# A hybrid encoder trunk on eight cores: transposed input maps, paired up tiles, and another order of the mixer's parameters

### What is the reference?

```python
def s5_mixer(u, ...):
    lam_bar = jnp.exp(lam * step)
    b_bar = ((lam_bar - 1.0) / lam)[:, :, None] * b
    bu = jnp.einsum('blgh,gph->blgp', ug, b_bar)
    _, states = lax.associative_scan(_ssm_combine, (a, bu), axis=1)
    y = jnp.einsum('blgp,ghp->blgh', states, c).real.reshape(bsz, seq_len, D_MODEL)
    y = y + d_skip.astype(f32) * u32
    g = jax.nn.gelu(y).astype(u.dtype)
    val, gate = jnp.split(g @ w_glu, 2, axis=-1)
    return val * jax.nn.sigmoid(gate)

def conv_ffn(h, w_up, conv_w, w_down):
    up = h @ w_up                                  # (tokens, 2 * 2816)
    up = lax.conv_general_dilated(up, conv_w..., padding=[(CONV_WIDTH - 1, 0)], ...)
    gate, val = jnp.split(up, 2, axis=-1)
    return (jax.nn.silu(gate) * val) @ w_down
```

### What was edited?

Three things are changed. The input maps' three parts are transposed one by one and copied as three, and their sums are formed by accumulating in the additions. All 44 up tiles are doubled; a gate tile and its value tile lie in two neighbouring banks and are copied and added as one; six accumulator banks stand where five were. The mixer's parameters come in another order on ScalarE and VectorE, and the sum of the two parts of c0 is made by TensorE and copied by ScalarE.

```diff
-        ACC = (0, 1, 2, 4, 5)
+        ACC = (0, 1, 4, 5, 6, 7)
...
-        doubled = lambda a: a < A_UP or A_DN <= a < A_K or A_UP <= a < A_DN and (a - A_UP) % 2 == 1
+        doubled = lambda a: a < A_K
...
+        up_bank = lambda m: ACC[(A_UP + 2 * m) % NACC]
+        up_pair = lambda m, start: ps[:, up_bank(m):up_bank(m) + 2, start:start + NU]
...
 # ScalarE, parameters
-            squares(0)
-
             eng.wait_ge(angles_ready, 1)
...
+            squares(0)
             eng.wait_ge(s5p_in, 16)
             run(c0[:, :, 2], by_block(s5p[:, 3]), ACT.Copy)
             run(c0[:, :, 1], by_block(s5p[:, 4]), ACT.Copy, scale=-1.0).then_inc(c0_ready, 1)
-            for n in range(1, NQR):
-                squares(n)
+            squares(1)
+            squares(2)
+            eng.wait_ge(lpow_ready, 1)
+            run(lam3[:, :, 0], in_blocks(lpow[0]), ACT.Copy).then_inc(lpow_ready, 1)
+            squares(3)
...
-            eng.wait_ge(lpow_ready, 1)
-            run(lam3[:, :, 0], in_blocks(lpow[0]), ACT.Copy).then_inc(lpow_ready, 1)
+            eng.wait_ge(c0_full, 1)
+            run(c0[:, :, 0], c0_ps, ACT.Copy).then_inc(c0_ready, 1)
...
 # ScalarE, mixer and first FFN
-            def map_copy(b):
-                eng.wait_ge(map_full, b + 1)
-                if b >= NWB:
+            def map_copy(b, parts):
+
+                eng.wait_ge(map_full, 2 * b + (1 if parts[0] == 0 else 2))
+                if b >= NWB and parts[0] == 0:
                     eng.wait_ge(v_full, b - NWB + 1)
-                for r in range(2):
-                    ins = run(win[:, b % NWB, r].rearrange("p q s -> p (q s)"), map_ps[r], ACT.Copy)
-                ins.then_inc(map_copied, 1)
+                for n in parts:
+                    run(win[:, b % NWB, n].rearrange("p q s -> p (q s)"), map_ps[n], ACT.Copy).then_inc(map_copied, 1)
...
             def up_beside(m):
                 eng.wait_ge(slab_used, S_UP + 2 * m + 2)
                 if m >= 2:
                     eng.wait_ge(conv_done, 2 * m - 2)
-                run(whole_up[m % 2][:, :], beside(A_UP + 2 * m + 1, NU), ACT.Copy).then_inc(up_low, 1)
+                run(whole_up[m % 2], up_pair(m, NU), ACT.Copy).then_inc(up_low, 1)
...
             for m in range(KF):
                 split(S_UP + 2 * m + NSPL)
                 if m >= 1:
-                    tap(m - 1, 1)
-                tap(m, 0)
+                    silu(m - 1)
                 if m >= 2:
                     act_high(m - 2)
+                up_beside(m)
                 split(S_UP + 2 * m + 1 + NSPL)
-                up_beside(m)
-                if m >= 1:
-                    silu(m - 1)
+                tap(m, 0)
+                tap(m, 1)
...
 # TensorE
-            def input_map(b):
-                pe.wait_ge(map_ready, b + 1)
-                if b >= 1:
-                    pe.wait_ge(map_copied, b)
-                for r in range(2):
+            def input_map(b, parts):
+
+                if parts[0] == 0:
+                    pe.wait_ge(map_ready, b + 1)
+                    if b >= 1:
+                        pe.wait_ge(map_copied, 3 * b)
+                else:
+                    pe.wait_ge(map_copied, 3 * b + 1)
+                for n in parts:
                     for q in range(PB):
-                        for n in (0, 2 - r):
-                            ins = mm(map_ps[r][:, q * P:(q + 1) * P],
-                                     win_t[:, b % 2, n, q].rearrange("p t h -> p (t h)"), ident,
-                                     start=n == 0, stop=n > 0)
+                        ins = tr(map_ps[n][:, q * P:(q + 1) * P], win_t[:, b % 2, n, q].rearrange("p t h -> p (t h)"),
+                                 ident)
                 ins.then_inc(map_full, 1)
 
             def additions(b):
-                pe.wait_ge(map_copied, b + 1)
+                pe.wait_ge(map_copied, 3 * b + 3)
...
                 for q in range(PB):
                     for r in range(2):
-                        for t in range(2):
-                            ins = mm(flat[t * S:(t + 1) * S, v_cols(r * PB + q)], win[:, b % NWB, r, q, t * S:(t + 1) * S],
-                                     u5[:, 2 * (PB * b + q) + t, 0:NV], start=True, stop=True)
+                        for n in (0, 2 - r):
+                            for t in range(2):
+                                ins = mm(flat[t * S:(t + 1) * S, v_cols(r * PB + q)],
+                                         win[:, b % NWB, n, q, t * S:(t + 1) * S],
+                                         u5[:, 2 * (PB * b + q) + t, 0:NV], start=n == 0, stop=n > 0)
...
             for i in range(NB + LAG):
...
                 if i + 1 < NB:
-                    input_map(i + 1)
+                    input_map(i + 1, (0, 1))
                 if i < SBB:
                     additions(i)
...
                 if i >= LAG and i != NB - 1:
                     outputs(i - LAG)
+                if i + 1 < NB:
+                    input_map(i + 1, (2,))
...
 # VectorE
-            dve.wait_ge(c0_ready, 1)
-            link(tt(c0[:, :, 0], c0[:, :, 1], c0[:, :, 2], ALU.add))
+            dve.wait_ge(c0_ready, 2)
...
             def up_whole(m):
                 dve.wait_ge(up_low, m + 1)
-                u = whole_up[m % 2][:, :]
-                tt(u, acc_of(A_UP + 2 * m + 1, NU), u, ALU.add).then_inc(up_sum, 1)
+                tt(whole_up[m % 2], up_pair(m, 0), whole_up[m % 2], ALU.add).then_inc(up_sum, 1)
...
             for m in range(KF):
-                if m >= 1:
-                    conv(m - 1, 1)
-                conv(m, 0)
                 ahead(S_UP + 2 * m + NSPL)
-                up_whole(m)
                 if m >= 1:
                     gated_act(m - 1)
                 if m >= 2:
                     act_low(m - 2)
+                up_whole(m)
                 ahead(S_UP + 2 * m + 1 + NSPL)
-            conv(KF - 1, 1)
+                conv(m)
```

More of the change, by code:

```diff
@@ L209, in trunk @@
     Z_WIN = z.col
-    win = z.put("win", NWB * 2 * PB * P)[:].rearrange("p (b r q s) -> p b r q s", b=NWB, r=2, q=PB)
+    win = z.put("win", NWB * 3 * PB * P)[:].rearrange("p (b n q s) -> p b n q s", b=NWB, n=3, q=PB)
     NCP = 5
@@ L225, in trunk @@
     zst = z.put("zst", NZ * 2 * PB * COLS)[:].rearrange("p (u r q c) -> p u r q c", u=NZ, r=2, q=PB)
-    ysb = [z.put("ysb0", 8 * TH), Zone(Z_XA + PB * 2 * LOC, 8 * TH).put("ysb1", 8 * TH)]
+    ysb = [Zone(Z_XA + n * PB * 2 * LOC, 8 * TH).put(f"ysb{n}", 8 * TH) for n in range(2)]
     xgf = Zone(Z_BBAR, 2 * PAIRS * HC).put("xgf", SBB * LOC)[:].rearrange("p (n c) -> p n c", n=PB)
@@ L259, in trunk @@
     cb = [pair("cbg", ND), pair("cbv", ND)]
-    whole_up = pair("whole_up", NU)
+    whole_up = [t[:, :].rearrange("p (q n) -> p q n", q=2) for t in pair("whole_up", 2 * NU)]
     NAB = 3
@@ L327, in trunk @@
         v_read = sem("v_read")
-        map_ready, gap_zero, lam_parts = sem("map_ready"), sem("gap_zero"), sem("lam_parts")
+        map_ready, c0_full, lam_parts = sem("map_ready"), sem("c0_full"), sem("lam_parts")
         map_full, map_copied, v_full, z_ready = (
@@ L370, in trunk @@
         ssq_ps = ps[:, 7, 0:4 * NCOL]
-        map_ps = [ps[:, 2 + r, :] for r in range(2)]
+        map_ps = [ps[:, 2 + n % 2, :] for n in range(3)]
         kern_ps = ps[:, 4, 0:TH]
@@ L422, in trunk @@
         lam_ps = ps[:, 5, 0:LAM_PS].rearrange("p (m k) -> p m k", k=T)
+        c0_ps = ps[:, 4, :].rearrange("p (b q h) -> p b q h", b=NB, q=PB)
         def powers(b, parts, first):
@@ L465, in acc_free @@
                 eng.wait_ge(gate_sum if (a - A_GLU) % 2 else value_sum, (a - A_GLU) // 2 + 1)
-            elif A_UP <= a < A_DN and (a - A_UP) % 2:
+            elif A_UP <= a < A_DN:
                 eng.wait_ge(up_sum, (a - A_UP) // 2 + 1)
-            elif A_UP <= a < A_DN:
-                eng.wait_ge(conv_done, a - A_UP + 1)
             elif A_DN <= a < A_K:
@@ L658, in split @@
                 else:
-                    eng.wait_ge(map_full, NB)
+                    eng.wait_ge(map_full, 2 * NB)
                     eng.wait_ge(kern_full, NB)
@@ L663, in split @@
                 run(w_hi[:, s % NSPL, 0:n], raw_of(s), ACT.Copy).then_inc(hi_done, 1)
-            map_copy(0)
+            map_copy(0, (0, 1))
+            map_copy(0, (2,))
             for i in range(NB + LAG):
@@ L669, in _ @@
                 if i + 1 < NB:
-                    map_copy(i + 1)
+                    map_copy(i + 1, (0, 1))
                 if i < NB - 2:
@@ L675, in _ @@
                     y_copy(i - LAG)
+                if i + 1 < NB:
+                    map_copy(i + 1, (2,))
                 if i == SBB + LAG:
@@ L720, in _ @@
                 run(xu[:, k, 0, :], xn[k % NXN], ACT.Copy).then_inc(xu_hi, 1)
[L722 to L732, removed]
             def up_beside(m):
@@ L737, in up_beside, with tap @@
                     eng.wait_ge(conv_done, 2 * m - 2)
```

(85 more changed lines are left out.)

### What did one profiled run look like?

The page is one execution under the profiler, slowest core; times in us unless marked ns, Lnnn a source line. Parts: engine busy times, 40 slices in busy tenths (PEclk is TensorE's granted clock), DMA queues, the critical chain, the costliest instruction groups (busy, mean ns, idle before and its releaser), DMA issues.

```text
span 471.2 us, 10624 instructions; the slowest of 8 cores (466.0 to 471.2 us)
## 1 busy us (share of the span) xinstructions
PE 426.4 (90%) x4285; PEld 344.6 (73%) x4285; DVE 320.7 (68%) x700; ACT 232.9 (49%) x472; POOL 24.2 (5%) x25
## 2 busy tenths in 40 slices
PE   0808999989996999999999999999997989999995
PEld 0608998869996999999999999999473434444531
DVE  7879999768786599999999977666149213443421
ACT  2693221168656486666767655655035124333320
POOL 2100454100000000000000000000000000000000
PEclk9967999999999799999999999999997999999999
DMA  8900564639985169788696879767919999999300
GB/s 227 329 31 1 96 115 84 97 65 259 337 263 170 45 193 299 223 273 270 222 309 190 277 229 315 222 200 254 314 64 282 328 341 332 320 352 343 138 1 22
DMA packets 30684, 99.32 MB, mean 211 GB/s; under 512 B 3563, under 2 KB 13101, under 8 KB 25261
## 3 DMA queue, kind: packets, MB, share of 16 engines
q1 hardware_dynamic: 29117, 96.07, 66.2%
q10 hardware_dynamic: 1520, 2.58, 1.7%
HBM read 97.40 MB, written 1.25 MB: 209 GB/s over the span
## 4 chain that ended last, share of the span: by engine, by line
PE 87%; ACT 5%; DVE 4%; DMA 2%; issue 1%; SPq 0%; ACTq 0%; DVEq 0%
PE ps L982 21%; PE ps L1050 12%; PE ps L983 10%; PE ps L884 7%; PE ps L1058 6%; PE ps L986 5%; PE ps L984 5%; PE ps L985 5%; PE ps L1246 4%; PE ps L938 2%; DMA u<-uraw 2%; PE ps L897 2%; PE ps L910 1%; PE ps L1065 1%; PE ps L932 1%
## 5 line engine op out<-in xcount | busy, mean ns | idle before, releaser
L1445 DVE TENSOR_TENSOR w_lo<-raw,w_hi 128x1024 fp32r<-128x1024 f32 (+1 forms) x88 | 104.9, 1196 | 22.3 <-ACT w_hi L663 22.3
L663 ACT ACTIVATE w_hi<-raw 128x1024 fp32r<-128x1024 f32 (+1 forms) x88 | 91.1, 1040 | 58.0 <-PE ps L983 29.6
L982 PE MATMUL ps<-xu,w_hi 128*128 128x424 f32 x176 | 56.2, 375 | 0.0
L982 PE MATMUL ps<-act,w_hi 128*128 128x420 f32 x176 | 53.2, 368 | 0.0
L984 PE MATMUL ps<-xu,w_hi 128*128 128x212 f32 x176 | 49.2, 280 | 3.4 <-DVE xu L1494 3.4
L986 PE MATMUL ps<-xu,w_lo 128*128 128x212 f32 x176 | 49.5, 281 | 0.0
L985 PE MATMUL ps<-xu,w_hi 128*128 128x212 f32 x176 | 49.2, 280 | 0.0
L884 PE MATMUL ps<-cst,win_t 128*128 128x128 f32 x256 | 33.4, 293 | 14.2 <-DVE win_t L1375 12.9
L983 PE MATMUL ps<-xu,w_lo 128*128 128x212 f32 x176 | 46.1, 262 | 0.0
L983 PE MATMUL ps<-act,w_lo 128*128 128x210 f32 x176 | 45.5, 259 | 0.0
L884 PEld LDWEIGHTS ps<-cst,win_t 128*128 128x128 f32 x256 | 31.9, 206 | 15.2 <-DVE win_t L1375 13.3
(11 more groups left out here) (319 smaller groups left out, 760.5 us busy)
## 6 DMA issues: line engine op xcount, KB each, us to landing
raw<-w_up SPq DMA_DIRECT2D x44, 512.0 KB, 5.4
raw<-w_glu SPq DMA_DIRECT2D x16, 512.0 KB, 12.8
raw<-w_dn SPq DMA_DIRECT2D x16, 448.0 KB, 5.7
big_act<-w_up SPq DMA_DIRECT2D x7, 1024.0 KB, 12.9
big<-w_up SPq DMA_DIRECT2D x6, 1024.0 KB, 19.3
big_raw<-w_up SPq DMA_DIRECT2D x5, 1024.0 KB, 14.6
big<-w_dn SPq DMA_DIRECT2D x5, 1024.0 KB, 16.0
toep<-kern_scratch SPq DMA_DIRECT2D x64, 64.0 KB, 3.3
```

Of the source, the lines that this page charges most:

```text
L663: run(w_hi[:, s % NSPL, 0:n], raw_of(s), ACT.Copy).then_inc(hi_done, 1)
L982: mm(acc_of(a, 2 * n), hi, x[:, k, :, :].rearrange("p e n -> p (e n)"), start=start, stop=False)
L1445: tt(w_lo[:, s % NSPL, n], raw_of(s)[:, n], f32(w_hi[:, s % NSPL, n]), ALU.subtract).then_inc(lo_done, 1)
```

### How fast was the old version?

| what | before |
|---|---|
| time, median of 3 runs | 472.09 us |
| the profiled execution: time, span | 473.21 us, 471.2 us |
| spans of the 8 cores | 466.0 to 471.2 us |
| granted TensorE clock, mean | 0.971 |
| PE busy, mixer 35 to 106 us | 66.0 of 71.0 us |
| DVE busy, 35 to 106 us | 61.7 of 71.0 us |
| ACT busy, 35 to 106 us | 22.9 of 71.0 us |
| PE, DVE, ACT busy, first FFN's up tiles, 154 to 268 us | 114.0, 103.1, 77.8 of 114.0 us |
| PE's share of the chain that ended last | 87% |

### What did the forecast say?

TensorE was taken to bound the first FFN's up tiles, TensorE and VectorE in turn the mixer. Gains of 4.5 + 3 + 4 = 11.5 us, all on the path that sets the end, gave 460.6 us, range 455 to 466.5 us.

### Did it help?

The kernel now needs 1.1% less time.

The whole change is 1.1% faster: the ratio to the kernel before is 0.9886 (95% interval 0.9869 to 0.9904), from 472.34 us to about 467.0 us (472.34 x 0.9886), a gain of 5.4 us. The forecast was 460.6 us with a range from 455 to 466.5 us.

What follows compares the result with a forecast made beforehand.

Steps and rivals of the forecast that it cites:

- The start of the mixer: Mixer start: lam copy ahead of phase maps, c0's addition off VectorE, gaps filled; first state scan about 4.5 us sooner.
- The 0.68 us for the addition of c0: Mixer start: taking the addition of c0 off VectorE saves 0.68 us, counted within the 4.5 us.
- this hold: Mixer start: exception that copies of the first maps, late on ScalarE, might hold the first state scan; no size given.
- The loop: Mixer loop: little gained in the first blocks, 1 to 1.5 us back at each of the last two scans; 3 us.
- The block's sum: Mixer loop: twelve transposes about 1.5 us, doubled additions 2.16 us; TensorE falls from 4.85 to 3.7 us a block, before waits.
- The waits of 0.7 us for the third part of a map: Mixer loop: about 0.7 us of TensorE's saving per block goes to waiting for the third map's copy.
- The first FFN: Up tiles: doubling all 22 undoubled tiles gives 0.23 x 22 = 5 us, counted as 4 us.
- The 1 us that the prediction took off: First FFN: 5 us counted as 4, VectorE nearly as full as TensorE, about 0.2 us more per pair, convolution steps returning as much.
- The way to the other side: VectorE bounds the FFN, losing 0.3 us a pair; map copies stall TensorE, mixer gains nothing; near 476 us; chance of slower 0.04.

### Why was the prediction right or wrong?

The forecast was 460.6 us as a sum of three gains: 4.5 us from an earlier start of the mixer, 3 us from its loop, 4 us from the first FFN. Measured were about 467.0 us, 5.4 us less than before. The main cause of this outcome: the first FFN's part, in which all up tiles are doubled, gives the whole gain, and the mixer gives none, because ScalarE copies the first input map only after two fills that TensorE's slower maps used to hide. With the FFN's part alone the median span of cores 0 and 1 fell by 6.1 us (466.75 us beside 472.85 us); with the mixer's part alone it did not fall (473.05 us beside 472.00 us); and with the first map's three copies moved ahead of the fills, nothing else changed, the mixer ended 6.2 us sooner than with the whole change, 5.8 us sooner than before it, and that span was 461.20 us, 11.65 us below the kernel before.

- **The start of the mixer, 4.5 us: the step that failed.** The part on VectorE came as forecast in size: its first input map began 4.57 us sooner, since the lambda copy no longer stood behind the phase maps (2.97 us) and the parameters' gaps were filled. The 0.68 us for the addition of c0 was booked wrongly: it ran at 38.37 us, behind the first map at 33.21 us, so it had no share in this, and the gaps gave about 1.6 us and not 1. What failed is the step from there to "the first state scan begins 4.5 us sooner": it began 1.9 us sooner. Between map and scan lies ScalarE's copy, and its program has the rho table and the padded matrix, 4.7 us together, ahead of it. The copy came at 38.66 us although TensorE had transposed the first two parts of the map by 32.9 us, and TensorE waited 6.4 us for it, in every core. The prediction named this hold in a half-sentence and did not price it, though the trace before showed ScalarE at those fills until 38.5 us. Moving the copies was the proof: the first scan then began at 43.5 us, 5.2 us sooner than before the change.
- **The loop, 3 us: failed as well.** From the first to the last scan it took 49.6 us, where it had taken 47.4 us. The block's sum was right: maps and additions went from 4.85 to 4.46 us of TensorE's chain, copy included, against a forecast of 4.4 us. What was wrong was to book it as time. TensorE began the loop late and at a granted clock of 0.51 to 0.56 (30 to 47 us, eight cores; 0.64 to 0.76 before), where the first additions took 3.1 us on the slowest core instead of the 2.0 us of later blocks; from then on VectorE waited for it ahead of 7 of 8 scans, while in the kernel before VectorE had set a pace of 6.3 us in several blocks. With the maps of before put back into the whole change TensorE was busy 12 to 13 of those 17 us, not 8.4 to 8.9, the clock was 0.63 to 0.85, and the mixer ended 1.7 us sooner; what the clock alone cost was not separated. With the copies early the loop took 46.9 us, 0.5 us less than before the change: even then the loop term was worth a sixth of the 3 us, and no run shows whether the transposed maps have a share in that.
- **The waits of 0.7 us for the third part of a map: right in size.** They measured 0.69 to 0.93 us. With a third bank for that part, and without the copy of the lambda powers that this bank had held, the mixer ended 3.2 us sooner, although VectorE and GpSimd slowed each other in that kernel; so these waits were probably not free, but they were not the main cause.
- **The first FFN, 4 us: right mechanism, undersized.** The mean over the cores is 5.85 us. A pair of tiles takes 4.88 us and not 5.13 us, 0.25 x 22 = 5.5 us. VectorE's second sum did not slow the pace: VectorE is now busy for 10.00 of 10 us in the stretch from 200 to 210 us, but TensorE does not wait. In the trace after, the four convolution steps start 0.35 us apart; before, a tile's second step started 0.47 us behind its first. The 1 us that the prediction took off for a nearly full VectorE was not lost.
- **The way to the other side** (VectorE becomes the FFN's bound, 0.3 us a pair, and the copies stall TensorE so that the mixer gains nothing, 476 us): the FFN half did not come. The mixer did gain nothing, but mainly by the copy of the first map behind the fills, and not by there being three copies. The sum was not right either: 0.3 x 22 = 6.6 us on 472.1 us is near 479 us.

### What carries over to other kernels?

When an engine's step gets shorter, look at what ran beside it on the engine that takes its result: work that was hidden behind the old step, here two fills on ScalarE, becomes the path, and the order in one queue decides. Count a stage's gain at the engine that ends it, and follow the lead of a faster engine through every hand-over to that point before booking it. The cheapest repair here was an order and no new buffer. A buffer that was moved to make room, and so removed a wait inside the blocks, gained 3.2 us of the mixer while the first copy was late, and cost 2.6 us on top of the repair.

### What did the runs show of the hardware?

- A float32 transpose of 128x128 is one instruction in the trace where a float32 matmul is two: eight follow each other in 1.06 us at a granted clock of 1.00, and in 1.94 us in the stretch whose granted clock was 0.57. With 12 transposes for 16 matmuls a block, the maps' instructions went from 256 to 96.
- VectorE and GpSimd slow each other when both read SBUF: GpSimd's three products took 5.02 us when the VectorE product beside them had two SBUF operands, and 3.10 us when one of VectorE's operands came from PSUM; VectorE's rotation sum took 1.22 us under GpSimd's products and its pair of scans, which began under them, 2.06 us, against 0.72 and 1.32 us in blocks without them. The Trainium skill, page "SBUF — State Buffer", section "Who interferes with whom", says that a VectorE instruction with two SBUF inputs contends with a GpSimd instruction that reads SBUF, and that one with at most one such input, outside the two-port performance modes, does not; these rows agree.
